# The planned order of the engines' steps in a fused decoder layer: planned forwards and backwards in turn, and the start planned too, its scalars by halves

## The edit

Four things. The planner goes forwards and backwards in turn, up to 12 times: a backward pass gives each step the latest time at which it may begin, the next forward pass uses that as its priority, and the plan with the earliest end is kept. Most durations of steps are changed, the delay from one engine to the next is 0.4 us from PE and 0.2 us from others, and each step comes after the last one of its kind on its engine. The set-up (constants, transposed convolution rows, small loads, zeros) becomes planned steps, with the loads of the rows of x first, the norm weights issued from ACT, and the weights of block 2 and of b, a, dt issued later. The scalars are computed in two halves, tiles 0 to 7 and 8 to 16, so the first half depends on the first eight tiles only; the buffers of the start have new places.

```diff
-HOP = 0.2
+HOP = dict(pe=0.4, dve=0.2, act=0.2, pool=0.2, sp=0.2, dma=0.2)
+TURNS = 12
...
     def add(self, eng, step, us, rank, after=(), ring=None, until=None, table=None):
+        if step[0] not in ('fm', 'tap', 'silu', 'z', 'zc', 'ktq', 'qtq', 'lv', 'sks'):
+            kind = self.last.get((eng, step[0]))
+            if kind:
+                after = [*after, (eng, kind)]
+            self.last[eng, step[0]] = step
         self.nodes[eng, step] = (us, rank, after, ring, until, table)
...
-        first = {k: TIE * nodes[k][1] - max(tail[k], FLOOR) for k in nodes}
+        best = now = self.forward(users, {k: TIE * self.nodes[k][1] - max(tail[k], FLOOR) for k in self.nodes})
+        assert now
+        for _ in range(TURNS):
+            now = self.forward(users, self.backward(users, now[0]))
+            if now is None:
+                break
+            if max(now[0].values()) < max(best[0].values()):
+                best = now
+        self.end = best[0]
+        return best[1]
...
+    def backward(self, users, done):
+        nodes, late, free = self.nodes, {}, {}
+        left = {k: len(v) for k, v in users.items()}
+        at = {k: 0.0 for k in nodes}
+        ready = [k for k in nodes if left[k] == 0]
+        while ready:
+            best = None
+            for k in ready:
+                t = max(at[k], free.get(k[0], 0.0))
+                key = (int(t * 10.0), -done[k])
+                if best is None or key < best[0]:
+                    best = (key, k, t)
+            _, k, t = best
+            late[k] = -t - nodes[k][0]
+            free[k[0]] = -late[k]
+            ready.remove(k)
+            for d in nodes[k][2]:
+                lag = (d[2] if len(d) > 2 else 0.0) + (HOP[d[0]] if d[0] != k[0] else 0.0)
+                at[d[:2]] = max(at[d[:2]], -late[k] + lag)
+                left[d[:2]] -= 1
+                if left[d[:2]] == 0:
+                    ready.append(d[:2])
+        return late
...
             else:
-                w = [(S, ('grow',), 3.0)]
+                w = [(S, ('grow', 0), 3.0), (P, ('nwt',))]
...
-            w += [(P, ('up', u - 1, 4 * tg + 3))] if u else [(S, ('grow',), 3.0), (V, ('sums',)), (A, ('xwc',))]
+            if u:
+                w.append((P, ('up', u - 1, 4 * tg + 3)))
+            elif a:
+                w.append((P, ('nT', 16, 1)))
...
 def plan_start(p):
+    p.add(S, ('rows',), 1.5, r)
+    p.add(S, ('small',), 3.0, r, [(S, ('rows',))])
+    p.add(P, ('cwt',), 4.5, r, [(S, ('rows',), 14.0)], 'R', (A, ('cw',)))
...
+    p.add(L, ('wab',), 2.4, r, [(S, ('norm', 5))])
+    p.add(S, ('zeros',), 0.3, r, [(S, ('norm', 13))])
     for t in range(17):
         r = -1000.0 + t
-        w = [(S, ('norm', t - 3), 6.0)] if t >= 3 else []
+        w = [('dma', ('x', t - 1))] if t else []
+        if t >= 3:
+            w.append((S, ('norm', t - 3), 1.5))
+        p.add('dma', ('x', t), 5.3, r, w)
...
-    p.add(P, ('ab0',), 7.0, r, t16, 'R', (V, ('ab',)))
-    p.add(P, ('ab1',), 0.5, r, [(P, ('ab0',))])
...
+    for a in (0, 1):
+        last = 16 if a else 7
+        w = [(A, ('nT', last, 0)), (V, ('nT', last, 1)), (L, ('wab',), 5.0)]
+        if a:
+            w += [(V, ('ga', 0)), (A, ('sc1', 0))]
+        p.add(P, ('ab', a), 4.0, r, w, 'R', (V, ('ab', a)))
...
     def norm(t):      # ACT
         act.wait_ge(*C.at('xin', t))
-        if t > 0:
-            act.wait_ge(*C.at('ss', t - 1))
-        done(act.activation(SQJ, XS[t % 3], AF.Square, accum_out=SSX[:, t:t + 1]), 'ss', t)
+        if t == 0:
+            act.wait_ge(*C.at('eps'))
+        if t >= 2:
+            act.wait_ge(*C.at('ps', 'hT', t - 2, 1))
+        done(act.activation(XNB[t % 2], XS[t % 3], AF.Square, accum_out=SSX[:, t:t + 1]), 'ss', t)
...
-        for k in range(3):
-            weights(k)
-        pool.dma_start(WAB3[:, :, 0:16], ...)
-        pool.dma_start(WAB3[:, :, 16:32], ...)
+        weights(0)
+        pool.memset(TMPA[0:5, 0:4608], 0.0).then_inc(C.inc('pool_step', 'rows0'))
+        done(pool.memset(hT3[:, :, 0:4], 0.0), 'hpad')
+        weights(1)
...
+        weights(2)
...
+        def wab():
+            pool.wait_ge(*C.at('xn', 5))
+            pool.dma_start(WAB3[:, :, 0:16], ...)
+            pool.dma_start(WAB3[:, :, 16:32], ...)
```

More of the change, by code:

```diff
@@ new lines, in add, with edges @@
+        self.nodes[eng, step] = (us, rank, after, ring, until, table)
+    def edges(self):
+        users = {k: [] for k in self.nodes}
+        for k, n in self.nodes.items():
+            for d in n[2]:
+                assert d[:2] in self.nodes, (k, d)
+                lag = (d[2] if len(d) > 2 else 0.0) + (HOP[d[0]] if d[0] != k[0] else 0.0)
+                users[d[:2]].append((k, lag))
+        return users
+    def lists(self):
+        users = self.edges()
+        left = {k: len(v) for k, v in users.items()}
+        tail = {}
+        todo = [k for k in self.nodes if left[k] == 0]
+        for k in todo:
+            tail[k] = self.nodes[k][0] + max([lag + tail[n] for n, lag in users[k]] + [0.0])
+            for d in self.nodes[k][2]:
+                left[d[:2]] -= 1
+                if left[d[:2]] == 0:
+                    todo.append(d[:2])
+        best = now = self.forward(users, {k: TIE * self.nodes[k][1] - max(tail[k], FLOOR) for k in self.nodes})
[8 more added lines that the diff above has]
+        return best[1]
@@ L85, in lists, with forward @@
+    def forward(self, users, first):
         nodes, done, free, table = self.nodes, {}, {}, None
         held = {r: [] for r in self.rings}
[L87 to L107, removed]
@@ L108, in lists @@
-        first = {k: TIE * nodes[k][1] - max(tail[k], FLOOR) for k in nodes}
-        ready = [k for k in nodes if left[k] == 0]
[L110 to L120, removed]
+        left = {k: len(n[2]) for k, n in nodes.items()}
@@ L121, in lists @@
+        at = {k: 0.0 for k in nodes}
+        out = {e: [] for e in ('pe', 'act', 'dve', 'pool', 'sp', 'dma')}
+        ready = [k for k in nodes if left[k] == 0]
         while ready:
@@ L148, in lists @@
             ready.remove(k)
-            for n in users.get(k, []):
+            for n, lag in users[k]:
+                at[n] = max(at[n], done[k] + lag)
                 left[n] -= 1
                 if left[n] == 0:
-                    at[n] = begin(n)
                     ready.append(n)
-        assert len(done) == len(nodes), [k for k in nodes if k not in done][:20]
-        self.end = done
-        return out
+        return done, out
+    def backward(self, users, done):
+        nodes, late, free = self.nodes, {}, {}
+        left = {k: len(v) for k, v in users.items()}
+        at = {k: 0.0 for k in nodes}
+        ready = [k for k in nodes if left[k] == 0]
[11 more added lines that the diff above has]
+            for d in nodes[k][2]:
+                lag = (d[2] if len(d) > 2 else 0.0) + (HOP[d[0]] if d[0] != k[0] else 0.0)
+                at[d[:2]] = max(at[d[:2]], -late[k] + lag)
+                left[d[:2]] -= 1
+                if left[d[:2]] == 0:
+                    ready.append(d[:2])
+        return late
 def period(u, a):
@@ L219, in plan_dense @@
                     last = -(-(t0 + n_) // 128) - 1
-                    w += [(A, ('nT', last, 0)), (V, ('nT', last, 1))]
+                    w += [(A, ('nT', last, 0)), (V, ('nT', last, 1)), (A, ('nw',))]
+                if u == 1 and q == 0 and c == 0:
+                    w += [(V, ('norm', 16))] if j < 2 else [(V, ('sums',)), (P, ('rows', 1))]
                 if c == nc_ - 1 and q == 0 and n >= 3:
@@ L275, in plan_dense @@
                     if u == 0:
-                        w.append((V, ('sums',)))
+                        w.append((V, ('norm', 16)))
                     if u >= 9:
@@ L427, in plan_gdn @@
                 w.append((S, ('gst', u - 1), 2.0))
+            if u == 0 and t % 8 == 0:
+                w.append((A, ('tot', t // 8)))
             p.add(V, ('up', u, t), 0.36 if t != 7 else 0.75, r, w)
@@ L1032, in build @@
     PBM = M.take("pbm", 2048)
+    QKM = M.take("qkm", 1024)
+    ZG = [M.take("zg%d" % i, 1024) for i in range(2)]
+    rbm_at = M.at
     RBM = [M.take("rbm%d" % i, 512) for i in range(2)]
@@ L1036, in build @@
     GBC = [M.take("gbc%d" % i, 512) for i in range(2)]
-    QKM = M.take("qkm", 1024)
-    ZG = [M.take("zg%d" % i, 1024) for i in range(2)]
     RHS = [M.take("rhs%d" % i, 128) for i in range(2)]
-    XB = [M.take("xb%d" % i, 128) for i in range(2)]
     XK = [M.take("xk%d" % i, 128) for i in range(2)]
     SB = [M.take("sb%d" % i, 128) for i in range(2)]
+    UB, RR, RT, TMB = (M.take(n, 256) for n in ("ub", "rr", "rt", "tmb"))
+    xb_at = M.at
+    XB = [M.take("xb%d" % i, 128) for i in range(2)]
     MIXG = M.take("mixg", 512)
     MST = [M.take("mst%d" % i, 512, BF16) for i in range(2)]
-    UB, RR, RT, TMB = (M.take(n, 256) for n in ("ub", "rr", "rt", "tmb"))
+    XNB = [Region(MX_AT + 8192 * i + 4096, 4096).take("xnb%d" % i, 2048, BF16) for i in range(2)]
```

(162 more changed lines are left out.)

324 lines of the change are left out of this document (164 added, 160 removed).

## What the kernel has to compute

```python
h = rmsnorm(x, attn_norm_w)
proj = h @ w_in                        # q,k,v | z_g | b | a | z_s | x,B,C | dt
q, k, v = silu(causal_conv(...));  q, k = l2norm(q), l2norm(k)
beta = sigmoid(b);  g = -exp(A_log) * softplus(a + dt_bias)
o  = gated_delta_chunked(q, k, v, g, beta, S)      # per chunk: triangular solve, then a chain over chunks
o  = rmsnorm(o, gdn_norm_w) * silu(z_g)
dt = softplus(dt_raw + dt_bias);  y = ssd_chunked(x, dt, A, B, C, h)
y  = rmsnorm((y + D * x) * silu(z_s), ssm_norm_w)
x  = x + concat(o, y) @ w_out
x  = x + (silu(rmsnorm(x) @ w_gate) * (rmsnorm(x) @ w_up)) @ w_down
```

## The kernel as it stood

| what | value |
|---|---|
| median of 3 runs | 3045.07 us (3039.37 to 3045.36) |
| the profiled execution's own time | 3038.26 us |
| its span, slowest core (core 0) | 3036.7 us |
| spans of the 8 cores | 3001.9 to 3036.7 us |
| granted TensorE clock, core 0, mean | 0.920 |
| PE busy | 2668.4 us (88%) |
| PE weight load busy | 1777.0 us (59%) |
| DVE busy | 1550.7 us (51%) |
| ACT busy | 872.0 us (29%) |
| chain that ended last | PE 75%, DMA 8%, DVE 8%, issue 5%, ACT 3% |

### Profiler output for the unedited kernel

The page is one execution under the profiler, slowest core; times in us unless marked ns, Lnnn a source line. Parts: engine busy times, 40 slices in busy tenths (PEclk is TensorE's granted clock), DMA queues, the critical chain, the costliest instruction groups (busy, mean ns, idle before and its releaser), DMA issues.

```text
span 3036.7 us, 57666 instructions; the slowest of 8 cores (3001.9 to 3036.7 us)
## 1 busy us (share of the span) xinstructions
PE 2668.4 (88%) x18956; PEld 1777.0 (59%) x18956; DVE 1550.7 (51%) x3514; ACT 872.0 (29%) x2280; POOL 227.2 (7%) x210
## 2 busy tenths in 40 slices
PE   3778899999998868879788879799999999999995
PEld 2566777777777747757666644444444444444442
DVE  4665776767776537667655521522333323333236
ACT  4634454455555333343321200200000000000003
POOL 2000000000000000000002200011001111011100
PEclk9789999999999869979867889799999999999997
DMA  9243343254344334464637892576456764567733
GB/s 241 72 84 58 69 72 66 54 81 67 65 74 66 53 30 46 49 67 39 134 72 203 207 178 77 81 84 71 52 60 70 84 76 51 56 70 84 79 33 125
DMA packets 517419, 250.46 MB, mean 82 GB/s; under 512 B 364649, under 2 KB 488453, under 8 KB 513418
## 3 DMA queue, kind: packets, MB, share of 16 engines
q0 software_dynamic: 307152, 105.00, 32.6%
q1 hardware_dynamic: 209982, 141.78, 19.4%
HBM read 302.02 MB, written 49.71 MB: 116 GB/s over the span
## 4 chain that ended last, share of the span: by engine, by line
PE 75%; DMA 8%; DVE 8%; issue 5%; ACT 3%; SPq 1%; DVEq 0%; POOL 0%; ACTq 0%; POOLq 0%
PE pb L1250 12%; PE pb L1679 11%; PE pb L1683 11%; PE pb L1691 11%; PE pb L1656 4%; PE pb L1284 4%; PE pb L1204 4%; PE pb L1194 2%; PE pb L1188 2%; PE pb L1416 1%; DMA xs<-xin 1%; PE pb L1409 1%; PE pb L1471 1%; PE pb L1522 1%; PE pb L1404 1%
## 5 line engine op out<-in xcount | busy, mean ns | idle before, releaser
L1250 PE MATMUL pb<-hT,w 128*128 128x348 bf16 (+1 forms) x2976 | 519.2, 323 | 35.0 <-DVE zg L2201 12.5
L1250 PEld LDWEIGHTS pb<-hT,w 128*128 128x128 bf16 x2976 | 296.5, 102 | 181.2 <-issue 37.5
L2194 DVE TENSOR_TENSOR fft<-sil,pb 128x512 bf16<-128x512 f32 x132 | 73.2, 554 | 609.7 <-PE pb L1683 609.7
L1679 PE MATMUL pb<-h2t,wg 128*128 128x512 bf16 (+1 forms) x2112 | 364.8, 326 | 1.3 <-DVE h2t L2194 1.3
L1683 PE MATMUL pb<-h2t,wu 128*128 128x512 bf16 (+1 forms) x2112 | 364.8, 326 | 0.0
L1691 PE MATMUL pb<-wd,fft 128*128 128x512 bf16 x1584 | 343.6, 379 | 7.2 <-DVE fft L2194 7.2
L2173 ACT ACTIVATE sil<-pb 128x512 f32<-128x512 f32 x132 | 64.7, 490 | 935.3 <-PE pb L1679 935.3
L2194 DVE TENSOR_TENSOR x<-x,pb 128x512 f32<-128x512 f32 x396 | 271.9, 688 | 84.0 <-PE pb L1691 83.4
L1679 PEld LDWEIGHTS pb<-h2t,wg 128*128 128x128 bf16 x2112 | 179.2, 98 | 170.2 <-issue 1.6
L1683 PEld LDWEIGHTS pb<-h2t,wu 128*128 128x128 bf16 x2112 | 178.7, 98 | 166.3
L1691 PEld LDWEIGHTS pb<-wd,fft 128*128 128x128 bf16 x1584 | 154.0, 98 | 193.2 <-issue 8.8
(11 more groups left out here) (386 smaller groups left out, 3829.6 us busy)
## 6 DMA issues: line engine op xcount, KB each, us to landing
w<-w_in POOLq DMA_DIRECT2D x52, 512.0 KB, 8.6
wd<-w_down POOLq DMA_DIRECT2D x11, 2048.0 KB, 22.5
wg<-w_gate POOLq DMA_DIRECT2D x44, 512.0 KB, 8.2
wu<-w_up POOLq DMA_DIRECT2D x44, 512.0 KB, 10.6
xs<-xin SPq DMA_DIRECT2D x17, 1024.0 KB, 6.6
xs<-xin SPq DMA_DIRECT2D x36, 256.0 KB, 3.1
y<-wd SPq DMA_DIRECT2D x9, 1024.0 KB, 4.1
gbc<-GRd SPq DMA_DIRECT2D x32, 256.0 KB, 4.1
```

The costliest lines, as they stand in the source:

```text
L1250: ins = pe.matmul(b[:, 0:n + 4], W3[:, kc, :], hT3[:, kc, t0:t0 + n + 4], start=(kc == 0), stop=(kc == 15))
L1679: ins = pe.matmul(b[:, 0:n], wg[:, kc, :], H2T3[:, kc, t0:t0 + n], start=(kc == 0), stop=(kc == 15))
L2194: done(dve.tensor_tensor(out, a, b, op), *what)
```

## Timing with the edit

New time over old: 0.9733, so faster.

The changed kernel takes 0.9733 of the time of the kernel before (95% interval 0.9703 to 0.9764), about 81 us less: 2957.5 and 2965.0 us against 3042.4 us (the median of four executions of the kernel before). In some executions the cores of one die or of both show a lower clock and take longer, two of the four here (they make the plain median 3014.67 us) and some of the later kernels'; those are left out of every ratio, and of a profile only the cores without it are read. The forecast was 3010 us.

What follows compares the result with a forecast made beforehand. TensorE was taken to set the time up to the planned part's end, with only its idle gaps fillable: 10 us (earlier norm) + 8 (scalars by halves) + 17 (better order) = 35 us, to 3010 us, range 2978 to 3042 us.

Steps and rivals of the forecast that it cites:

- What bounds the part is TensorE, and the change can only fill its gaps: Up to the planned part's end: TensorE sets the time, arithmetic stays the same, so only its idle gaps can be filled.
- The fixed order behind it stays: Behind the planned part: the order is fixed and the change leaves it as it was; no term in the sum.
- The norm begins about 10 us earlier, and halves are worth 8 us, 18 in all: Start: x rows first save 10 us; scalars by halves remove 8 of 19 us idle between 125 and 200 us.
- The planner gets a tenth of the 182 us idle from 200 to 1600 us, 17 us: From 200 to 1600 us: better order fills about a tenth of TensorE's 182 us idle, 17 us.
- cover for the chain of state updates: Beyond 200 us: projection steps can cover waits between engines, such as 21.2 us in 21 waits on the state's update.
- The sum: Start to 1600 us: 10 + 8 + 17 = 35 us saved, to 3010 us.
- The rival: Tight plan, late steps stall engines: idle from 1000 to 1600 us grows 53 us against 18 saved; 3080 us; slower 0.13.

## Review

### Why the forecast was wrong: the turns were worth four times their term

The main cause of the 81 us is the planning forwards and backwards in turn, in which each step's priority became its latest time to begin in a whole plan and the best of the plans was kept. With the turns alone taken away (a single forward pass, all the rest of the change kept) the kernel took 0.9969 [0.9937, 1.0002] of the time before, against 0.9733 with them: 72 us. With the earlier start taken away too it took 0.9997 [0.9968, 1.0026]; with that start taken away and the turns kept, 0.9753 [0.9685, 0.9822].

Point by point:

- **"What bounds the part is TensorE, and the change can only fill its gaps": half right.** TensorE is 75% of the chain that ended last, after as before. Up to the output projection it was idle for 235 instead of 293 us, and that is gaps filled. But nearly the same matmuls also kept it busy for 1444 instead of 1478 us (means of the eight cores), while its mean granted clock in that part rose from 0.89 to 0.90. The sum had no term for this: 34 us.
- **"The fixed order behind it stays": nearly.** It gave back 10 us, as the output projection caught up with its last inputs.
- **"The norm begins about 10 us earlier, and halves are worth 8 us, 18 in all": about right.** The first norm began 11.3 us sooner and the first update of the state 34.7 us sooner. With the start put back and the turns kept, the mean span of the cores was 18 to 25 us longer, and the slowest core's time some 10 us (2971 against 2957.5 and 2965 us). With a single pass the start was worth 0.3% (0.9969 against 0.9997, intervals that overlap).
- **"The planner gets a tenth of the 182 us idle from 200 to 1600 us, 17 us": this step failed.** No row stood behind the share, and the turns measured 72 us. The mechanism named with it, cover for the chain of state updates, isn't what paid either: TensorE's waits for that update came to 21.0 us after and 21.2 us before. What paid has two parts. The projections ended 39 us sooner with the turns (at 1359.1 us) than with a single pass (1397.7 us). And the stretch behind them, up to the output projection, took 323 us instead of 374.
- **The sum stopped at 1600 us and gave the sample steps no term.** The second part lies there. With the turns kept for the units' steps but the sample steps in order of rank, the projections ended as early as in the changed kernel (1360.6 us), the stretch took 372.9 us, and the kernel took 0.9848 [0.9804, 0.9891]: 35 us of the gain gone. The other way round, with a single pass but the sample steps in order of their tails, the stretch fell from 373.9 to 340.4 us and the ratio to 0.9910 [0.9877, 0.9944]. By rank the samples' gated-delta states go first and the state-space states behind them, by latest time the two run side by side: the last gated-delta state was stored 107 us ahead of the output projection with a single pass, 163 us with the sample steps by rank and 60 us in the changed kernel. That this is how the order saves time is argued from these times and wasn't tested by itself. With the sample steps by rank the one slowest core read also lost 46.5 us to a single late load; with a single pass there was no such wait.
- **The rival (a plan so tight that late loads stall everything, 3080 us) didn't come about.** Nor did the plan lean on close estimates: with the old durations and delays in the same 12 turns the kernel took 0.9698 [0.9645, 0.9751], no worse than the changed one.

By these kernels the 72 us part into 37 us for the order of the units' steps and 35 us for that of the sample steps, but not exactly: each kernel is one plan out of many, and moving one step moves hundreds of others. Two more things stay open: how much of the gain is the backward pass and how much the choice of the best of thirteen plans, and what the rule for steps of one kind does by itself, which wasn't run.

### What to carry to other kernels

A gain that appears early in a span isn't kept until the last shared bound has moved: here, with a single forward pass, 41 to 51 us won in the units' steps were gone at the end of the sample steps, within 2 us of the time before. So ask of each stage behind a gain what it is bound by and whether its own order has changed too. In a list scheduler, a priority that treats all short tails alike leaves the last stage unplanned; the latest time to begin, from a backward pass over a finished plan, orders it too, and was worth more here than closer durations. And where a forecast rests on "a tenth of the idle time", bound it from above by what the idle time and the lower clock cost together, up to the end of the last stage that the change can reach. The time of a launch is that of its slowest core, so compare the spans of all cores too before calling a gain lost.

### What the runs showed of the hardware

One and the same load, that of sg, landed in 7.6 us in the changed kernel, in 11.5 us with a single pass and in 21.07 us with the sample steps by rank. The engines' share was high each time while it was under way (0.95, 0.93 and 1.09), and what the core moved meanwhile was 319, 264 and 210 GB/s; which of the other transfers made the difference isn't shown. The stores of the sample's state-space states, 1024 KB each, took 5.1 us at best and 37.9 us at worst from issue to landing in the changed kernel. In the full stretch ahead of the output projection a core moved about 200 GB/s (179 to 223 in windows of 25 us of the single-pass kernel from 1700 to 1775 us, core 7). The Trainium skill, "Perfetto Trace Analysis", What "DMA-bound" means, tells transfers bound by the 16 DMA engines from those bound by the issuing engine's sequencer; these windows, with a share of the engines at 1.04 to 1.17, look like the first sort.

TensorE's granted clock was 0.50 from 1600 to 1625 us of the kernel with the sample steps by rank (core 3), where it ran no matmul at all.
